# One stage for the sample attention and the mLSTM, with gate rows taken into the projection and cache stores issued on SyncE

**Profile.** One profiled execution on the slowest core, in us unless ns is written; L12 is line 12 of the kernel. 1 busy time (PEld: TensorE's weight loads), 2 busy tenths in 40 slices (PEclk: granted clock), 3 DMA queues, 4 the chain that ended last, 5 costly groups with the idle time before them and its releaser, 6 DMA issues. The chain is left out here.

```text
span 1635.2 us, 20121 instructions
## 1 busy us (share of the span) xinstructions
PE 1488.8 (91%) x8061; PEld 710.5 (43%) x8061; DVE 650.2 (40%) x1050; ACT 216.8 (13%) x390; POOL 0.3 (0%) x5
## 2 busy tenths in 40 slices
PE   6999999864686998999999999999999999999977
PEld 4777776651553444333333333333333333333333
DVE  5555565345043614233333324333333333323343
ACT  2101110221030002011111101111011111101122
POOL 0000000000000000000000000000000000000000
PEclk9999999987787998999999999999999999999988
DMA  5888889499667992899999999999999999999960
GB/s 185 312 333 312 308 324 365 185 311 426 258 221 273 378 408 103 338 396 428 428 429 428 428 429 428 429 429 428 428 428 429 429 428 427 429 429 429 428 254 29
DMA packets 70528, 584.17 MB, mean 357 GB/s; under 512 B 6060, under 2 KB 8592, under 8 KB 42704
## 3 DMA queue, kind: packets, MB, share of 16 engines
q1 hardware_dynamic: 63856, 572.07, 85.7%
q10 hardware_dynamic: 6624, 11.41, 1.9%
HBM read 569.78 MB, written 67.80 MB: 390 GB/s over the span
## 5 line engine op out<-in xcount | busy, mean ns | idle before, releaser
L1676 PE MATMUL eG<-ring,hBT 128*64 128x512 f32 x1008 | 262.6, 599 | 2.3 <-DMA ring<-w 2.3
L1676 PE MATMUL eL<-ring,hBT 128*64 128x512 f32 x1008 | 259.0, 592 | 0.0
L1718 PE MATMUL eY<-ring,hBT 128*64 128x512 f32 x1024 | 233.9, 598 | 22.0 <-ACT hBT L1758 22.0
L1827 DVE SCALAR_TENSOR_TENSOR h<-eS,rgg,h 128x512 f32<-128x512 f32 (+1 forms) x192 | 135.0, 743 | 208.9 <-PE eS L1702 205.1
L1800 DVE TENSOR_SCALAR xT<-eG 128x512 f32<-128x512 f32 x32 | 22.1, 692 | 301.9 <-PE eL L1676 301.9
L411 PE MATMUL psT<-whi,xhi 128*128 128x512 f32 x336 | 136.6, 407 | 2.8 <-ACT zg L485 2.8
L1676 PEld LDWEIGHTS eL<-ring,hBT 128*64 128x64 f32 x1008 | 72.4, 137 | 143.9 <-issue 143.9
L411 PE MATMUL psT<-wlo,xhi 128*128 128x512 f32 x336 | 132.2, 393 | 0.0
L411 PE MATMUL psT<-whi,xlo 128*128 128x512 f32 x336 | 131.5, 391 | 0.0
L1718 PEld LDWEIGHTS eY<-ring,hBT 128*64 128x64 f32 x1024 | 68.0, 136 | 144.5 <-issue 114.9
L1676 PEld LDWEIGHTS eG<-ring,hBT 128*64 128x64 f32 x1008 | 66.1, 136 | 129.5 <-issue 120.1
(11 more groups left out here) (416 smaller groups left out, 1265.3 us busy)
## 6 DMA issues: line engine op xcount, KB each, us to landing
ring<-w SPq DMA_DIRECT2D x190, 2048.0 KB, 18.6
wraw<-w_in SPq DMA_DIRECT2D x42, 1024.0 KB, 7.1
k_s<-cache_k SPq DMA_DIRECT2D x8, 2040.0 KB, 10.7
v_s<-cache_v SPq DMA_DIRECT2D x8, 2040.0 KB, 31.6
ring<-CT ACTq DMA_DIRECT2D x8, 1024.0 KB, 19.4
C_s<-ring SPq DMA_DIRECT2D x8, 1024.0 KB, 10.6
k_s<-cache_k SPq DMA_DIRECT2D x4, 2032.0 KB, 9.8
v_s<-cache_v SPq DMA_DIRECT2D x4, 2032.0 KB, 9.7
```

What stands on the lines that cost most here:

```text
L1676: last = pe.matmul(ps[64 * hh:64 * hh + 64, :], xgT[:, k % 4, (k // 4) * CAP:(k // 4 + 1) * CAP], src[:, c, col:col + 512], start=False, s ...
L1718: last = pe.matmul(pY[64 * hh:64 * hh + 64, :], acT[:, k % 4, (k // 4) * CAP:(k // 4 + 1) * CAP], ring[:, c, col:col + 512], start=False, ...
L1827: dve.scalar_tensor_tensor(out=x, in0=pSc[c][0:R, :], scalar=rgg[0:R, t:t + 1], in1=x, op0=ALU.mult, op1=ALU.add).then_inc(S["acc"], 1)
```

**Timings so far.**

| | us |
|---|---|
| median of 3 runs (lowest to highest) | 1636.36 (1634.91 to 1640.58) |
| the profiled execution: its time | 1636.94 |
| the profiled execution: its span, first to last instruction | 1635.2 |
| stage 3 in it: first PE instruction to first of stage 4 | 365.5 to 445.3 |
| stage 4 in it: until the first product of stage 5 | 445.3 to 511.9 |

**Task.**

```python
mq, mk, mv, mo, mi, mf, aq, ak, av, ga, gb = split_proj(xn, w_in[i])
hA, C, n, m = mlstm_branch(mq, mk, mv, mo, mi + b_igate[i], mf + b_fgate[i], m_norm[i], C0, n0, m0)
...
b = jnp.cumsum(fc, axis=-1)                       # fc = log_sigmoid(mf), per head
dmat = jnp.where(causal, b[..., :, None] - b[..., None, :] + ic[..., None, :], -jnp.inf)
mj = jnp.maximum(inter, jnp.max(dmat, axis=-1))   # needs a running maximum
sc = jnp.einsum('bhje,bhse->bhjs', qc, kc) * jnp.exp(dmat - mj[..., None])
num = jnp.einsum('bhjs,bhsd->bhjd', sc, vc) + a_int[..., None] * jnp.einsum('bhde,bhje->bhjd', C, qc)
h = num / jnp.maximum(jnp.abs(den), jnp.exp(-mj))[..., None]
C_new = a_c[..., None, None] * C + jnp.einsum('bhs,bhsd,bhse->bhde', ws, vc, kc)
...
s = jnp.einsum('bthe,btjhe->bthj', q, kg) * (E ** -0.5)     # sample attention over the caches
p, l, lse = masked_softmax_stats(s, valid[None, :, None, :])
o = jnp.einsum('bthj,btjhe->bthe', p, vg.astype(jnp.float32)) / l[..., None]
```

**Patch.**

- The gate rows are computed in the projection: `forget_rows`, `log_rows`, `gate_rows` and sixteen `scan_step` calls, one for each of DVE's first 19 chunks, in place (`grow` has four rows of 288 for each head instead of two); ACT's two functions stand ahead of its first block.
- The 34 stores of new cache rows are issued by SP behind its last weight chunk, not by ACT ahead of block 13.
- Stages 3 and 4 become one block. PE's list alternates scores or values of a sample with parts of a head. DVE takes the softmax's scores ahead of its work on head 2, and the division by the sum moves from the 1280 columns of the probabilities to the 128 columns of the result. The ten transposes get three banks instead of one.
- The state tiles get other homes (buffers that are free by then) and are loaded between the value tiles; `w_pa` is loaded when the values of samples 6 and 7 are consumed. The states' stores go from SP's to ACT's list.
- `h` of the sample tokens is loaded again in stage 5, since a state tile now lies there.

```diff
+            nb = 4 + 9
+            sp.wait_ge(s_rope, 3)
+            for out in (s_e0, s_e1, s_e2):
+                sp.wait_ge(out, nb)
...
+                            store(sp, dst[r:r + P], za[:, t, z0:z0 + GW])
+                    for j in range(AH):
+                        store(sp, outs_s[g][c][0, :, WB[g] - NT:WB[g], j, :],
+                              zaw[NS * j:NS * (j + 1), 3 * (1 + c) + g, :])
-            def stores():
...
+            act.wait_ge(s_row, 1)
+            act.activation(tmp, tmp, ACT.Exp).then_inc(s_rowa, 1)
+            act.wait_ge(s_rowa, 1)
+            act.activation(tmp, tmp, ACT.Ln, bias=1.0).then_inc(s_rowa, 1)
...
-                if z0 == ZGA:
-                    stores()
...
+
+            def forget_rows():
+
+                link(dve.tensor_scalar(tmp, bsum, -1.0, None, ALU.mult))
+                link(dve.tensor_tensor(tmp, bsum, tmp, ALU.min))
+                dve.tensor_scalar(bsum, bsum, 0.0, None, ALU.min).then_inc(s_row, 1)
+                dve.wait_ge(s_row, 1)
+
+            def log_rows():
+                dve.wait_ge(s_rowa, 2)
+                link(dve.tensor_tensor(bsum, bsum, tmp, ALU.subtract))
+
+            def scan_step(row, step, op):
...
+                d = 1 << step
+                a, b = (row, tmp) if step % 2 == 0 else (tmp, row)
...
+            def gate_rows():
+                link(dve.tensor_tensor(cg, cg, bsum, ALU.subtract))
+                link(dve.tensor_copy(mx, cg))
             for n, (i, z0, w, k0, nk) in enumerate(CHUNKS):
                 if n + AHEAD < len(CHUNKS):
                     prepare(n + AHEAD)
+                if n == 0:
+                    forget_rows()
+                elif n == 1:
+                    log_rows()
+                elif n < 10:
+                    scan_step(bsum, n - 2, ALU.add)
+                elif n == 10:
+                    gate_rows()
+                elif n < 19:
+                    scan_step(mx, n - 11, ALU.max)
...
+    HOMES = (((xct[:, 0:2 * HT], 2), (zaflat[:, 14 * HT:16 * HT], 2)), ((hrest[:, 3 * HT:6 * HT], 3), (xct[:, 2 * HT:3 * HT], 1)),
+             ((cb[:, a0:a0 + MH * HT], MH),), ((zm[:, 0, 0:2, :].rearrange("p c n -> p (c n)"), MH),), ((kv0[:, 0:MH * HT], MH),),
+             ((vflat[:, 0:MH * HT], MH),), ((kv1[:, 0:MH * HT], MH),),
+             ((kv0[:, MH * HT:AH * NKEY], 3), (kv1[:, MH * HT:5 * HT], 1)))
+    PARTS = [len(home) for home in HOMES]
+    homed = lambda i: 16 * (PARTS[i] + (PARTS[i - 4] if i >= 4 else 0))
...
+    psA = pb(ap, "psA", [P, 3, 512])
+    psV = psA[:, 0:2, :].rearrange("p a (b e) -> p (a b) e", e=AD)
+    psN = psA[:, 2, 3 * P:4 * P]
...
+            def state_tile(i):
+                if i >= 4:
+                    sp.wait_ge(s_ct[i % 4], homed(i - 4))
+                j = 0
+                for place, heads in HOMES[i]:
+                    sp.dma_start(place, CT[:, j:j + heads, i].rearrange("p h k v -> p h (k v)")).then_inc(s_ct[i % 4], 16)
+                    j += heads
...
+                if i == 9:
+                    state_tile(0)
+                if i == 11:
+                    sp.wait_ge(s_new, 1)
+                    sp.wait_ge(s_qm, 4)
+                    sp.dma_start(nrow, n_rows).then_inc(s_ld, 16)
+                    sp.dma_start(ntok, n_tok).then_inc(s_ld, 16)
+                    state_tile(1)
+                    sp.wait_ge(s_nm, 1)
+                    state_tile(2)
+            sp.wait_ge(s_mtse, MH)
+            sp.wait_ge(s_wk, 2 * MH)
+            state_tile(3)
+            sp.wait_ge(s_used, 13)
+            state_tile(4)
+            sp.wait_ge(s_num, MH)
+            state_tile(5)
+            sp.wait_ge(s_used, 14)
+            state_tile(6)
+            state_tile(7)
+            sp.wait_ge(s_cq, 1)
+            for i in range(4):
+                sp.wait_ge(s_used, 15 if i == 0 else 16)
+                sp.dma_start(wa[:, 2 * i:2 * i + 2, :],
+                             w_pa[0].rearrange("(k p) n -> p k n", p=P)[:, 2 * i:2 * i + 2, :]).then_inc(s_wa, 16)
...
+            trans_q(0)
+            pe.wait_ge(s_te, 2)
...
+            last.then_inc(s_new, 1)
+            trans_k(0)
+            pe.wait_ge(s_qm, 4)
+            key_scores(0)
+            key_scores(1)
+            columns()
+            head_scores(0)
+            head_maxima(0, 0)
+            key_scores(2)
+            head_state(0, 1)
+            trans_q(1)
+            key_scores(3)
+            head_out(0)
+            trans_k(1)
+            key_scores(4)
+            key_scores(5)
+            head_scores(1)
+            head_maxima(1, 1)
+            key_scores(6)
+            head_state(1, 2)
+            trans_q(2)
+            head_out(1)
+            trans_k(2)
+            key_scores(7)
+            head_state(2, 2)
+            head_scores(2)
+
+            pe.wait_ge(s_ex, 1)
+            for n in range(10):
+                last = pe.transpose(psA[:, n // 4, (n % 4) * P:(n % 4 + 1) * P], ssS[:, n * P:(n + 1) * P], ident)
+                if n % 4 == 3 or n == 9:
+                    last.then_inc(s_pt, 1)
+            head_maxima(2, 3)
+            trans_q(3)
+            pe.wait_ge(s_pe, 3)
+            key_values(0)
+            key_values(1)
+            head_out(2)
+            trans_k(3)
+            key_values(2)
+            key_values(3)
+            head_scores(3)
+            head_maxima(3, 3)
+            key_values(4)
+            head_state(3, 4)
+            head_out(3)
...
+            key_values(5)
...
+            key_values(6)
...
+            def state_product(i):
+                pe.wait_ge(s_ct[i % 4], homed(i))
+                for half in range(2):
+                    for j in range(MH):
...
+            pe.wait_ge(s_qmm, 3)
+            state_product(0)
+            state_product(1)
+            key_values(7)
...
+            pe.wait_ge(s_w_, MH + 1)
+            pe.wait_ge(s_hh, 2 * MH)
+            pe.matmul(psN_[:, 0:MD + 1], wt[:, 0:P], sv, start=True, stop=True).then_inc(s_num, 1)
+            pe.wait_ge(s_wk, 2 * MH + 1)
+            pe.wait_ge(s_arg, 3 * MH + 1)
+            pe.matmul(psX[0:NS, 0:MD], CBc("bhsel"), wk[:, 0, :], start=True, stop=True).then_inc(s_nn, 1)
+            for i in range(2, 6):
+                state_product(i)
             pe.wait_ge(s_hb, 1)
...
+            evac_q(0)
...
+            head_exp(0)
+            state_out(0)
+            evac_q(1)
+            squares(0)
+            head_exp(1)
+            state_out(1)
+            evac_q(2)
             act.wait_ge(s_nm, 1)
             act.activation(ssS[:, :], ssS[:, :], ACT.Exp, bias=sst[:, 0:1], accum_out=sst[:, 1:2]).then_inc(s_ex, 1)
+            state_copy(2)
             for n in range(3):
                 act.wait_ge(s_pt, n + 1)
                 c = min(4, 10 - 4 * n)
-                act.activation(spT[:, 4 * n:4 * n + c, :].rearrange("p a b -> p (a b)"), psR[:, 0:c * P], ACT.Copy).then_inc(s_pe, 1)
+                act.activation(spT[:, 4 * n:4 * n + c, :].rearrange("p a b -> p (a b)"), psA[:, n, 0:c * P], ACT.Copy).then_inc(s_pe, 1)
+            head_exp(2)
+            state_store(2)
+            squares(1)
+            squares(2)
+            head_exp(3)
+            state_out(3)
```

More of the change, by code:

```diff
@@ L296, in layer @@
     zaw = sb(mid, "zaw", [P, 9, AD])
-    grow = sb(mid, "grow", [MH, 2, TOK])
+    grow = sb(mid, "grow", [MH, 4, TOK])
+    cg, bsum, mx, tmp = (grow[:, i, :] for i in range(4))
     st = ExitStack()
@@ new lines, in head_out @@
+            def head_out(hd):
+                pe.wait_ge(s_w_, hd + 1)
+                if hd >= 1:
+                    pe.wait_ge(s_hh, 2 * hd)
+                wts = ((0, 0, 0, True, True), (1, 1, 0, True, False), (1, 2, 1, False, True))
+                for to, w_, tk, first, end in wts:
+                    pe.matmul(psN_[:, to * MD:(to + 1) * MD], wt[:, w_ * P:(w_ + 1) * P], vaug[:, tk, hd, 0:MD], start=first, stop=end)
+                    last = pe.matmul(den(to), wt[:, w_ * P:(w_ + 1) * P], vaug[:, tk, hd, MD:MD + 1], start=first, stop=end,
+                                     skip_group_check=True)
+                last.then_inc(s_num, 1)
@@ new lines, in _ @@
+            last.then_inc(s_mt, 1)
+            key_values(5)
+            pe.wait_ge(s_mte, MH + 1)
+            pe.wait_ge(s_w_, MH)
+            pe.wait_ge(s_hh, 2 * MH)
+            for half in range(2):
+                last = pe.matmul(psSC[:, 0:P], sT[:, 2 + half, :], sT[:, half, :], start=(half == 0), stop=(half == 1))
+            last.then_inc(s_ms_, 1)
+            pe.wait_ge(s_co, 2 * MH)
+            pe.matmul(psM[:, 0:P], ones[0:MH, :], xrow[:, 0, :], start=True, stop=True).then_inc(s_mm, 1)
@@ new lines, in _ @@
+            key_values(6)
+            def state_product(i):
+                pe.wait_ge(s_ct[i % 4], homed(i))
+                for half in range(2):
+                    for j in range(MH):
+                        last = pe.matmul(psC[32 * j:32 * j + 32, 0:MD], qmm[:, half, i, 32 * j:32 * j + 32],
```

(19 more changed lines are left out.)

599 lines of the change are left out of this document (270 added, 329 removed).

**After the run.** The kernel now needs 2.5% less time.

The changed kernel takes 1596.64 us (median of 4 runs, 1594.43 to 1600.15), the kernel before in the same session 1637.54 (1634.91 to 1640.58). The ratio is 0.9752, with a 95% interval of 0.9726 to 0.9777: 40.9 us less. Predicted were 1594.5, range 1588 to 1609. The profiled execution took 1594.43 us, its span is 1592.6, 42.6 less than before.

The account below looks back on a forecast made before the run. Stage 3 was taken as bound by transfers, stage 4 by the chain PE, DVE, ACT. 1636.9 - 37.4 (merged stage) - 4.5 (stores) = 1595.0; with medians 0.6 below the profiled execution, 1594.5 us, range 1588 to 1609.

Parts of the forecast that it names:

- The merged stage: Stages 3 and 4 laid over each other, bound by transfers: stage 5 starts at 474.5 instead of 511.9, 37.4 us earlier.
- 2.6 for tiles asked for late: Merged stage: 2.6 us added to the transfers' 471.9 for late tile requests, putting stage 5 at 474.5.
- The sum of bytes: Merged stage: value tiles, state tiles, stores, small loads and `w_pa` behind sample 7's tile end at 469.9 us.
- The boundary of 2.0: Merged stage's end: 2.0 us, between 1.0 and 2.9, from the last byte to stage 5's first product.
- PE alone: Merged stage by PE's work and waits alone: it ends at 460.4 at clock 1.00, 469 at 0.90, 478 at 0.81.
- The rival that PE's list becomes the bound: Merged stage: at mean clock 0.75 stage 5 starts at 485.4, total 1601 to 1613 us; chance 0.27.
- The clock: PE's mean granted clock in the merged stage: about 0.9, against 0.81 before, since PE's waits become fewer.
- The fall that I expected at the softmax: Merged stage: one fall of PE's clock at the softmax, within an expected clock of about 0.9.
- The stores: -4.5: Projection: cache stores moved from ACT to SP remove 4.46 us of PE's time; SP's issuing taken as costing nothing.
- The gate rows: hidden: Projection: DVE's 13.4 us of gate rows, 0.7 us in each of 19 chunks, hide beside its 3.15 us waits.
- One reload of `h` against one barrier less: zero: Stage 5: reloading 131 kB of `h`, 0.3 us, cancels against one barrier less, net zero.

Follow-up runs that it names:

- e1: The changed kernel run a second time with no edit; 1596.25 us, ratio 0.9758.
- e2: The changed kernel with the 34 cache stores put back from SP to ACT, ahead of block 13; 1599.33 us.
- e7: The changed kernel with state tiles 0 to 2 asked for behind the last value tile instead of between the value tiles; 1596.15 us.
- e12: The changed kernel with only the reload of x_sample (131 kB) asked for behind w_pa in the merged stage; 1595.38 us.
- e3: The changed kernel loading one head of four for state tiles 2 to 6, same number of products, part of the result wrong; 1587.5 us.
- e8: The changed kernel with value step 3 carried out four times, 5.2 us more PE work at full clock; 1593.52 us.
- e10: The changed kernel with the small stores n_s, m_p and m_s issued by ACT instead of by SP behind w_pa; 1593.38 us, ratio 0.9735.
- e5: The kernel before with only the 34 cache stores moved from ACT to SP; 1631.55 us against 1635.76, ratio 0.9970.
- e6: The changed kernel with the gate rows computed in the merged stage, behind the query masks, instead of in the projection; 1609.1 us.
- e9: The kernel before, unchanged, run a second time; 1638.8 us, ratio 1.0008.

**Why the prediction was right, step by step.**

- **The merged stage: right mechanism, sized 4.6 us too long.** Predicted 109.0 us from its first product to stage 5's, measured 104.4, with 104.6 to 105.8 in e1, e2, e7 and e12. The term "2.6 for tiles asked for late" was wrong: no tile was late, and e7 shows that even without the spread none would have been. The sum of bytes was about 1.5 too long: they ended near 463, 103 us after the stage began, not 104.4. Transfers as the bound: shown twice, by e3 (fewer bytes, 7 to 8 us less) and by e8 (5.2 us more work, 0.9 to 2.3 longer).
- **The boundary of 2.0.** Its size was right (about 1.5). What ended last at the barrier, the store of `m_s` behind `w_pa` on SP's queue, was not in my sum, but it did not set the start: in e10, without it, the first product comes 105.0 us after the stage's start, released by `w_pa` itself.
- **PE alone.** I had 95 us at clock 1.00 and 103.5 at 0.90 from the stage's first product; e3 shows that it is 97.6 or less. Clock expected about 0.9, measured 0.91 over 361 to 470. The rival that PE's list becomes the bound is out by some 7 us or more.
- **The clock.** It stood at 0.94 to 1.00 while the list changed bank and partner at every step, and at 0.87 and 0.57 only in the stretches with the 6.59 us wait and the idle end; e8, which filled that wait, has 1.00 there. The 0.94 has one fall in it, to 0.50 from 372 to 375, behind two waits of PE for DVE (2.46 and 0.77 us). The fall that I expected at the softmax did not come: 1.00 from 398 to 409. The Trainium skill, "TensorE: Matmul & The Clock Gate", section "A second HAM failure mode: psum-queue depth-cycling", describes swings between the two levels under such cycling; in this trace they did not happen: behind that one fall the clock stayed at 1.00 from 377 to 413.
- **The stores: -4.5.** Right: 4.46 between the first two profiles once their start is taken out, 3.9 in e2, 4.2 in e5's medians. SP needed 22.5 us for 34 stores and none of them was on the path.
- **The gate rows: hidden.** Right: 276.20 us with and without them. DVE's waits beside them are shorter by about 0.4 on most chunks, not 0.7. I called the move worth nothing by itself and said only that DVE must be free for the heads; e6 gives that its size: in the stage the rows cost 13 to 16 us, a third of the whole gain.
- **"One reload of `h` against one barrier less: zero" failed.** From stage 5's first product to the end the three kernels with the old stage 4 took 1123.3 to 1124.8, mean 1124.2; the changed kernel and e1, e2, e3, e6, e7, e8 and e12 took 1125.0 to 1129.3, mean 1127.4. Some 3 us come back. The reload explains at most 0.8 of it. About 3 us of wait stand ahead of the last block's transposes in all but e8 of these eight, and e8's rest is the shortest, 1125.0; whether the change causes that wait stays open. In the experts between nothing is lost: one and the same row of theirs stands 811.7 to 812.4 us behind the end of `w_o` in the three old kernels and 810.5 to 812.5 in the changed ones.
- **Stage 2** was 1.6 us shorter in the first profile (54.9 to 53.3), but e9, with the old code, also took 53.0: an execution's scatter, not the change. It goes with the clock: 54.9 us at 0.91, 53.0 to 53.3 at 0.94, and 56.9 in e10's profile at 0.85.

So the 1594.5 owes part of its closeness to luck. In the first profile the merged stage was 4.6 us and stage 2 1.6 us shorter than I had it, the rest 4.9 and the stores' part 0.5 longer, and these cancelled to within 1 us. Of the change's other parts, the division on 128 columns, the three banks and the alternation of PE's list were not tried alone. Profiles and times also differ a little: the spans of the changed kernel (1591.2 and 1592.6) are 44 us below those of before (1635.2 and 1636.8), the medians 40.4 and 40.9.

**What to carry to other kernels.**

When two stages are laid over each other, add up the bytes first: here 41 MB set the length to 2%, PE could take 5 us more work for 1 to 2 us of the stage and nothing of the time, and moving three tiles behind others made no difference since the queue was never empty. Look at what stands last on a queue before a barrier: a store of 128 bytes behind a 4 MB load held all engines, and with them the next stage's requests, though not its first product. When a stage's time is compared between profiles, measure from a point behind the scatter: the distance taken that way in the projection repeated to 0.01 us in eleven kernels. And use the transfer engines' idle stretch at a barrier for loads that the next stage needs, if that stage is bound by them.

**What the runs showed of the hardware.**

- Filling a wait with useless matmuls did not make the kernel slower: e8 did 5.2 us more work, kept the clock at 1.00 where it had been 0.87, and took 1593.5 us against 1596.2, of which some 3 us are another wait, absent from its profile.
- A long pause (e6: PE busy 1.55 of 12 us) cost PE more than itself: the 12 us behind it ran at 0.50, though PE was busy for 10.96 of them.
- A small store waited for the load ahead of it on its queue: the 128 bytes of `m_s` landed 12.9 us after their issue behind `w_pa`. Issued on ACT's queue (e10) they landed about 4 us after it, some 9 us ahead of PE's first product on `w_pa`.
